# Chunk attention of a streaming-encoder layer: items of one score bank, three sum banks, and query evacuation shared by two engines

## What was changed

An item becomes one unit with one bank: three banks (0, 1, 2) go round for scores, and the scores are written two items ahead of the step instead of one. Bank 3 joins banks 6 and 7 for the sums of the projections, for the length of the stage. Every item now has an exponential of at most 512 columns, so that there are 312 of them. Of a query sum (tiles 1 to 7), ScalarE copies partitions 64 to 127 and VectorE partitions 0 to 63. The points at which side work is placed are counted in the new, smaller items.

```diff
@@ -240,7 +240,7 @@
             cbase.append(len(citems))
             shapes = ((-1,), (-4, 1), (-3, 2), (-2, 3), (0,)) if t else ((0,), (1,), (2,), (3,))
             units = [(t, h, dks) for h in range(8) for dks in shapes]
-            citems += [units[a:a + 2] for a in range(0, len(units), 2)]
+            citems += units
         NC_ = len(citems)
 
         def c_cols(dk):
@@ -256,13 +256,13 @@
             return dks == ((0,) if t else (3,))
 
 
-        c_end = {(t, h): n for n, item in enumerate(citems) for t, h, dks in item if c_last(t, dks)}
+        c_end = {(t, h): n for n, (t, h, dks) in enumerate(citems) if c_last(t, dks)}
 
         def c_ended(n):
             return [th for th, m in sorted(c_end.items()) if m == n]
 
 
-        c_turn = {c_end[t, 2 * i + 1] + 5: (t, i) for t in range(NT) for i in range(4)}
+        c_turn = {c_end[t, 2 * i + 1] + 7: (t, i) for t in range(NT) for i in range(4)}
 
         def blocks(buf, n=128):
             return buf.rearrange("p (a c) -> p a c", c=n)
@@ -308,14 +308,14 @@
         c_steps, job_at, c_order = {}, {}, []
         for t in range(NT):
             n0, n1 = cbase[t], cbase[t + 1] if t + 1 < NT else NC_
-            shorts = [(n0 + 2, n0 + 4, ("sq", t, 0)), (n0 + 3, n0 + 6, ("skv", t, 0))]
+            shorts = [(n0 + 3, n0 + 8, ("sq", t, 0)), (n0 + 5, n0 + 10, ("skv", t, 0))]
             if t > 0:
-                shorts += [(n0 + 5, n0 + 12, ("K0", t - 1, 0)), (n0 + 7, n0 + 14, ("V0", t - 1, 0))]
+                shorts += [(n0 + 9, n0 + 18, ("K0", t - 1, 0)), (n0 + 13, n0 + 22, ("V0", t - 1, 0))]
             if t == NT - 1:
-                shorts += [(n0 + 10, n0 + 15, ("K0", t, 0)), (n0 + 13, n0 + 17, ("V0", t, 0))]
+                shorts += [(n0 + 16, n0 + 26, ("K0", t, 0)), (n0 + 22, n0 + 30, ("V0", t, 0))]
             for n, (a, i) in c_turn.items():
                 if n0 <= n < n1:
-                    shorts.append((n, min(n + 3, n1 - 1), ("T", a, i)))
+                    shorts.append((n, min(n + 5, n1 - 1), ("T", a, i)))
             longs = [(w, t + 1, i) for w, i in JOBS] if t + 1 < NT else []
             total = sum(JOB_MM[j[0]] for j in longs) + sum(JOB_MM[j[0]] for _, _, j in shorts)
             weave(n0, n1, longs, shorts,
@@ -447,16 +447,18 @@
             return 7 if p == 1 else 0
 
         def pe_prog(e):
-            last = [6]
-            user = {6: None, 7: None}
-
-            def two(signal, key, inside=False):
-
-                b = 13 - last[0]
+            spare, last = [6, 7], [6]
+            user = {3: None, 6: None, 7: None}
+
+            def two(signal, key, inside=False, second=None):
+
+                b = spare[(spare.index(last[0]) + 1) % len(spare)]
                 if user[b]:
                     e.wait_ge(*user[b][0].at(user[b][1]))
-                user[b] = (signal, key)
-                if not inside:
+                    if user[b][2]:
+                        e.wait_ge(*user[b][2].at(user[b][1]))
+                user[b] = (signal, key, second)
+                if not inside or len(spare) == 3:
                     last[0] = b
                 table[("bank", signal.name, key)] = b
                 return bank(b)
@@ -574,7 +576,7 @@
                             e.wait_ge(*h2_in[t % 2].at(t))
                             if t == 0:
                                 e.wait_ge(*big_in.at(3))
-                        acc[job] = two(q_row if w == "q" and t else evac, job)
+                        acc[job] = two(evac, job, False, q_row if w == "q" and t else None)
                     if w == "v":
                         lhsT, rhs = hk[:, i * 128:(i + 1) * 128], wbig[:, W_V + k * 512:W_V + (k + 1) * 512]
                     else:
@@ -610,20 +612,19 @@
                     c_t(t, i, inside)
 
             def c_s(n):
-                if n >= 2:
-                    e.wait_ge(*c_exp.at(n - 2))
-                for u, (t, h, dks) in enumerate(citems[n]):
-                    if c_first(t, dks) and h % 2 == 0:
-                        e.wait_ge(*evac.at(("k", t, h // 2)))
-                        if t:
-                            e.wait_ge(*q_row.at(("q", t, h // 2)))
-                    for dk in dks:
-                        c0, c1 = c_cols(dk)
-                        kb = (h // 2) * 1536 + ((4 * t + dk) % 12) * 128
-                        q0 = (t % 2) * 4096 + h * 512
-                        mm = e.matmul(bank(2 * (n % 2) + u)[:, c0:c1], lhsT=cak[:, kb:kb + 128],
-                                      rhs=qx[:, q0 + c0:q0 + c1], start=dk == dks[0], stop=dk == dks[-1],
-                                      skip_group_check=True)
+                if n >= 3:
+                    e.wait_ge(*c_exp.at(n - 3))
+                t, h, dks = citems[n]
+                if c_first(t, dks) and h % 2 == 0:
+                    e.wait_ge(*evac.at(("k", t, h // 2)))
+                    if t:
+                        e.wait_ge(*q_row.at(("q", t, h // 2)))
+                for dk in dks:
+                    c0, c1 = c_cols(dk)
+                    kb = (h // 2) * 1536 + ((4 * t + dk) % 12) * 128
+                    q0 = (t % 2) * 4096 + h * 512
+                    mm = e.matmul(bank(n % 3)[:, c0:c1], lhsT=cak[:, kb:kb + 128], rhs=qx[:, q0 + c0:q0 + c1],
+                                  start=dk == dks[0], stop=dk == dks[-1], skip_group_check=True)
                 mm.then_inc(*c_score.done(n))
 
             def turned(b, rows):
@@ -644,23 +645,23 @@
                 if n == 0:
                     for tl in range(2):
                         e.wait_ge(*ln_read.at(("n2", 3, tl)))
-                for u, (t, h, dks) in enumerate(citems[n]):
-                    if c_first(t, dks) and (t, h) >= (0, 2):
-                        e.wait_ge(*c_o.at((t, h - 2) if h >= 2 else (t - 1, h + 6)))
-                    if c_first(t, dks) and h == 0:
-                        e.wait_ge(*evac.at(("v", t, 3)))
-                    if u == 0:
-                        e.wait_ge(*c_prob.at(n))
-                    for dk in dks:
-                        c0, c1 = c_cols(dk)
-                        v0 = ((4 * t + dk) % 12) * 8 * VW + h * VW
-                        P = half(pbC, 2 * (n % 3) + u)
-                        for c in range(c0, c1, 128):
-                            mm = e.matmul(bank(4 + h % 2)[:, c:c + 65], lhsT=P[:, c:c + 128], rhs=VEc[:, v0:v0 + 65],
-                                          start=c_first(t, dks) and c == 0,
-                                          stop=c_last(t, dks) and dk == dks[-1] and c == 384, skip_group_check=True)
+                t, h, dks = citems[n]
+                if c_first(t, dks) and (t, h) >= (0, 2):
+                    e.wait_ge(*c_o.at((t, h - 2) if h >= 2 else (t - 1, h + 6)))
+                if c_first(t, dks) and h == 0:
+                    e.wait_ge(*evac.at(("v", t, 3)))
+                e.wait_ge(*c_prob.at(n))
+                for dk in dks:
+                    c0, c1 = c_cols(dk)
+                    v0 = ((4 * t + dk) % 12) * 8 * VW + h * VW
+                    P = half(pbC, n % 6)
+                    for c in range(c0, c1, 128):
+                        mm = e.matmul(bank(4 + h % 2)[:, c:c + 65], lhsT=P[:, c:c + 128], rhs=VEc[:, v0:v0 + 65],
+                                      start=c_first(t, dks) and c == 0,
+                                      stop=c_last(t, dks) and dk == dks[-1] and c == 384, skip_group_check=True)
                 mm.then_inc(*c_pv.done(n))
 
+            spare[:] = [3, 6, 7]
             for w, i in JOBS:
                 if (w, i) == ("q", 2):
                     for tl in range(2):
@@ -670,9 +671,10 @@
             e.wait_ge(*pconst.at("qx"))
             e.wait_ge(*const.at("VEc"))
             c_s(0)
+            c_s(1)
             for n in range(NC_):
-                if n + 1 < NC_:
-                    c_s(n + 1)
+                if n + 2 < NC_:
+                    c_s(n + 2)
                 for job, k, inside in c_steps.get(n, ()):
                     c_mm(job, k, inside)
                 if n > 0:
@@ -693,6 +695,7 @@
                         e.wait_ge(*(evac.at(("V0", 7, 0)) if i == 0 else sevac.at(("V", i, 7))))
                         if i == 0:
                             e.wait_ge(*c_exp.at(NC_ - 1))
+                            e.wait_ge(*user[3][0].at(user[3][1]))
                         if i == 1:
                             e.wait_ge(*tabs.at("krows"))
                 for a in range(2):
@@ -805,6 +808,7 @@
                     if k == 3:
                         mm.then_inc(*sproj.done(job))
 
+            spare[:], last[0] = [6, 7], 6
             e.wait_ge(*lat.at((7, "q1")))
             for a in range(2):
                 for k in range(2):
@@ -995,12 +999,10 @@
             def c_move(w, t, i):
                 if w == "q":
                     key = (w, t, i)
-                    q0, b = (t % 2) * 4096 + 2 * i * 512, held(q_row, key)
+                    q0 = (t % 2) * 4096 + (2 * i + 1) * 512
```

(57 more changed lines are left out.)

## What the kernel has to compute

```python
h = modulate(rmsnorm(x, mix_norm), sh2, sc2)
z = h @ w_in      # MLA latents | chunk-attention q, k, v | two branch gates
y_a = mla_attention(q_lat, kv_lat, k_pe_raw, ...) @ w_branch_a
y_b = chunk_attention(ca_q, ca_k, ca_v, rel_bias) @ w_branch_b
merged = sigmoid(gate_a) * y_a + sigmoid(gate_b) * y_b
x = x + g2[:, None, :] * (merged @ w_out)

def chunk_attention(q, k, v, rel_bias):   # 8 heads of 64; chunks of 64 positions
    # every chunk attends to itself and the 8 chunks before it
    s = einsum('bnqhd,bnkhd->bnhqk', q, kb) * 64 ** -0.5 + bias
    s = where(valid, s, -1e30)
    p = softmax(s)
    return einsum('bnhqk,bnkhd->bnqhd', p, vb)
```

## The kernel as it stood

| | |
|---|---|
| time, median of three executions | 3521.79 us |
| the three executions | 3281.06, 3521.79, 3648.64 us |
| the profiled execution's own time | 3293.58 us |
| its span on the slowest core | 3292.1 us |
| spans of the eight cores | 3258.2 to 3292.1 us |
| TensorE matmul busy | 3108.2 us (94%) |
| VectorE busy | 1346.1 us (41%) |
| ScalarE busy | 1422.0 us (43%) |
| first and last score matmul of the chunk stage | 1038.5 and 1423.1 us |

### Profiler output for the unedited kernel

The page is one execution under the profiler, slowest core; times in us unless marked ns, Lnnn a source line. Parts: engine busy times, 40 slices in busy tenths (PEclk is TensorE's granted clock), DMA queues, the critical chain, the costliest instruction groups (busy, mean ns, idle before and its releaser), DMA issues.

```text
span 3292.1 us, 54577 instructions; the slowest of 8 cores (3258.2 to 3292.1 us)
## 1 busy us (share of the span) xinstructions
PE 3108.2 (94%) x19474; PEld 1504.0 (46%) x19474; DVE 1346.1 (41%) x2329; ACT 1422.0 (43%) x1877; POOL 160.0 (5%) x313
## 2 busy tenths in 40 slices
PE   3999999999999888889999998899999999999997
PEld 1444444444444444445555554444444444444443
DVE  4223535424415566632333444533335324433312
ACT  3112423444214656678787775642233224123311
POOL 0000100100002000001111000000001000000101
PEclk9889999999999999999999999999999999999999
DMA  9869666544642101178998526426426633732322
GB/s 254 190 141 214 220 198 191 170 132 134 155 127 74 41 27 40 44 124 140 149 153 149 116 92 215 142 69 207 158 90 178 203 117 111 225 120 87 124 69 87
DMA packets 157236, 450.59 MB, mean 137 GB/s; under 512 B 16048, under 2 KB 48816, under 8 KB 143280
## 3 DMA queue, kind: packets, MB, share of 16 engines
q1 hardware_dynamic: 126752, 354.52, 35.4%
q0 software_dynamic: 30224, 92.59, 15.8%
HBM read 395.44 MB, written 126.35 MB: 158 GB/s over the span
## 4 chain that ended last, share of the span: by engine, by line
PE 84%; DMA 5%; ACT 4%; DVE 3%; issue 3%; SPq 0%; ACTq 0%; DVEq 0%; POOL 0%; POOLq 0%
PE pp L526 36%; PE pp L543 18%; PE pp L703 6%; PE pp L791 6%; PE pp L583 4%; PE pp L757 3%; PE pp L726 3%; PE pp L746 2%; DMA adaw<-wada 1%; PE pp L624 1%; ACT pbM L1059 1%; DMA side<-wbf 1%; DMA zin<-zT 1%; ACT qx L1002 1%; PE pp L780 1%
## 5 line engine op out<-in xcount | busy, mean ns | idle before, releaser
L526 PE MATMUL pp<-hT,ringb 128*128 128x512 bf16 x2816 | 626.1, 380 | 1.2 <-DVE oNm L1397 1.2
L526 PE MATMUL pp<-hT,ring 128*128 128x512 bf16 x2752 | 622.7, 391 | 0.0
L1059 ACT ACTIVATE pbM<-pp 128x1024 bf16<-128x1024 f32 x512 | 517.9, 1024 | 163.9 <-PE pp L703 134.7
L1156 DVE TENSOR_TENSOR act<-sg,pp 128x512 bf16<-128x512 f32 x352 | 241.6, 687 | 808.9 <-PE pp L526 632.8
L905 ACT ACTIVATE sg<-pp 128x512 f32<-128x512 f32 x352 | 208.4, 593 | 779.5 <-PE pp L526 776.4
L526 PEld LDWEIGHTS pp<-hT,ring 128*128 128x128 bf16 x2752 | 275.6, 100 | 345.5 <-issue 89.4
L526 PEld LDWEIGHTS pp<-hT,ringb 128*128 128x128 bf16 x2816 | 275.9, 98 | 334.3 <-issue 3.7
L543 PE MATMUL pp<-act,ringb 128*128 128x512 bf16 x1408 | 308.0, 379 | 0.0
L543 PE MATMUL pp<-act,ring 128*128 128x512 bf16 x1408 | 307.8, 379 | 0.0
L791 PE MATMUL pp<-h,wbig 128*128 128x512 bf16 x1024 | 294.0, 379 | 3.2 <-DVE zs L1373 2.1
L726 PEld LDWEIGHTS pp<-VE,pbM 128*128 128x128 bf16 x4224 | 203.5, 97 | 122.2 <-issue 3.6
(11 more groups left out here) (156 smaller groups left out, 2683.1 us busy)
## 6 DMA issues: line engine op xcount, KB each, us to landing
ringb<-wbf SPq DMA_DIRECT2D x44, 1024.0 KB, 6.0
adaw<-wada SPq DMA_DIRECT2D x72, 512.0 KB, 6.5
ring<-wbf SPq DMA_DIRECT2D x33, 1024.0 KB, 7.2
zT<-zs SPq DMA_DIRECT2D x128, 256.0 KB, 4.6
side<-wbf SPq DMA_DIRECT2D x64, 512.0 KB, 5.6
zin<-zT SPq DMA_DIRECT2D x64, 512.0 KB, 6.3
wbf<-wsrc POOLq DMA_DIRECT2D x92, 256.0 KB, 7.7
ringb<-wbf SPq DMA_DIRECT2D x32, 704.0 KB, 4.1
```

The source lines that it names most:

```text
L526: mm = e.matmul(bank(b + hf), lhsT=R[:, b0:b0 + 128], rhs=hrow(f, k, tl), start=k == 0, stop=k == 7)
L1059: e.activation(out=dst, in_=src[:, :], func=AF.Exp, scale=SCALE_MLA).then_inc(*s_exp.done(n))
L1156: e.tensor_tensor(out=actrow(f, j, tl), in0=half(sgt, s % 2), in1=bank(pair_at(f, p, s) + 1), op=ALU.mult).then_inc(*act_row.done((f, p, s)))
```

## A guess before measuring

TensorE was taken to bound the chunk stage; 21 us of bank waits gone less 3 us for ScalarE in the last tile took 3281.06 to about 3263 us. The stated prediction was 3265 us, range 3235 to 3560 us.

## Measured

The edit saved 0.53% of the run time.

The changed kernel takes 3263.95 us (median of seven executions) beside 3281.06 us before (median of seven); the ratio is 0.9947, 95% interval 0.9931 to 0.9963. That is 3281.06 x 0.0053 = 17 us less, a difference clear of the noise and within 2%. It is read from the one profiled execution of each kernel; that of the changed kernel with two sum banks was taken twice (368.3 us on six cores, 368.2 us on eight).

What follows compares the result with a forecast made beforehand.

Steps and rivals of the forecast that it cites:

- TensorE bounds the stage and only its idle time can be won: Chunk stage, about 390 us: TensorE's matmuls stay unchanged, so at most its idle 60 us, 1.8% of the span, can go.
- about 21 of 32 us of waits would go: Side work's matmuls waiting for a sum bank: a third bank and split query copy remove two thirds of 32 us.
- the four waits counted: Side-work matmuls behind a copy or logarithm emptying one of two banks: 11.1 + 7.7 + 6.8 + 6.3 = 32 us.
- ScalarE pays about 4 us net and mostly off the path: Exponentials in halves cost ScalarE 20 us more; some 16 us return from query copies; off the path except last tile.
- The last tile, for which 3 us were charged: Last tile, without projections: ScalarE's dearer exponentials are on the path, 20 pairs x 0.15 us = 3 us.
- TensorE might be held by shorter distance between the stages of an item: At the scores, two single banks ahead: bursts stall TensorE 0.25 us at 280 items, 70 us, giving about 3330 us.
- the forecast of 18 us less: Whole kernel: 21 us of waits gone less 3 us in the last tile; quickest execution 3281.06 becomes about 3263 us.

## Looking back

### Why the prediction was right, and which of its steps were not

**The main cause of the outcome is the split of the query copy (ScalarE and VectorE each take one half of a query sum out of its bank), not the third sum bank.** The changed kernel is 17 us faster (ratio 0.9947, interval 0.9931 to 0.9963), nearly all of it in the chunk stage, 380.7 to 364.5 us. With the split alone on the kernel before, the stage took 367.0 us and the kernel's ratio was 0.9949 (0.9925 to 0.9973). From there, making the items finer as well (one score bank in place of two) gave 368.2 us, and the third sum bank on top 364.5 us: -13.7, +1.2 and -3.7 us. Taken the other way round, finer items alone gave 383.2 us, with the third bank 375.9 us, and with the split 364.5 us: +2.5, -7.3 and -11.4 us. The split is the largest part in either order; what the third bank is worth depends on it, 7.3 us without the split and 3.7 us with it.

**That TensorE bounds the stage and only its idle time can be won: held.** On the core compared, TensorE was busy 324.20 us before and 324.08 us after; its idle time fell by 14.3 us and the stage by 14.4 us.

**That about 21 of 32 us of waits would go, as they came from the lack of a free sum bank, which a third bank and a shorter query copy would end: the size held, the cause was put wrong in the main.** Over all such waits the trace shows 43.5 us before and 18.6 us after. But with the third bank taken out of the changed kernel, and all else left, they were 19.4 us. With the split alone they were 32.1 us, with finer items alone 30.7 us, but the finer items paid it back elsewhere. What kept the banks was their reader: ScalarE copied a query sum in two instructions of 0.59 us one after the other, behind an exponential, and then had the statistics' logarithm to do. With ScalarE again copying both halves in the changed kernel, 11.4 us of the 16.3 came back in spite of three banks. A wait for a bank does not tell whether banks are few or the one that empties them is late; the line after the arrow (`qx`, `rsl`, both ScalarE's) did tell. One of the four waits counted, 6.8 us behind the copy of the keys, did not go at all (6.7 us after), since that copy is VectorE's and was not changed; the 6.3 us behind VectorE's copy of the latent sums stayed with the split alone and went with the finer items.

The Trainium skill, in "Perfetto Trace Analysis", section "Optimizing Tensor Performance", says that independent matmul groups should rotate through different PSUM banks, so that the emptying of one overlaps the next group's matmuls. By that rule the third bank helps, and it does: 3.7 us here. The idle time named in the trace accounts for less than 1 us of it (18.6 and 19.4 us); the rest appears as busy time of TensorE (324.1 us beside 327.3 us on one core). It is waiting all the same: the profile gives a 512-column matmul 0.38 us, but in the trace its successor can start 0.22 us after it, so that the first 0.16 us of a wait are counted as busy. From start to start, the places where the side work passes on to a statistics matmul or to transposes took 21.4 us with three banks and 25.3 us with two, which is the whole difference of the stage on that core (363.1 and 366.6 us).

**That ScalarE pays about 4 us net and mostly off the path: held.** Its busy time in the stage rose by 5.6 us, from 230.5 to 236.1; an exponential of 512 columns took 0.596 us, where 0.586 was assumed. The last tile, for which 3 us were charged, took 32.1 us after and 31.8 us before on the mean of the eight cores, by the time from the last projection matmul to the last score; on the two cores of each kernel with the least it was 1 to 2 us longer (29.6 and 30.2 beside 28.3 and 28.7 us).

**That TensorE might be held by shorter distance between the stages of an item: named as a danger, given no term in the sum, and it came true at another place.** It was expected at the scores. It came in front of the value product, which waited 3.6 us for VectorE's multiply before and 18.2 us after on the core compared, up to 3.6 us before and 17 to 19 us after on all. Counted in items the scores moved from one ahead to two; counted in time the distance to the value product shrank, as before three slices of side work lay between them and now four of half the size. Taking the values one item later brought this wait down to 5.8 us, which shows the cause; the stage then took 357.5 us, and without the longest wait at the scores 351.6 us beside 362.2 us. So the forecast of 18 us less, beside 16.3 us in the stage and 17 us for the kernel, was near in part by luck, because two misses offset each other: more waiting went than was counted (24.9 us on one core where 21 were put down, and 4.3 us behind the normalization, which were not counted), and 14.6 us of new waiting were left out.

The Trainium skill, in "Perfetto Trace Analysis", section "Optimizing Scalar/DVE Operations", advises that where ScalarE or VectorE is not saturated but causes bubbles on other engines, breaking up instructions may let work be done sooner. These runs agree for one of two cases: finer items alone, with exponentials of half the size, won nothing (383.2 beside 380.7 us), giving half of a copy to the other engine won 13.7 us.

**The range and the point.** The time, 3263.95 us, is 1 us from the 3265 us predicted, and within the range, whose upper end was set by the spread of single executions and not by the mechanism.

### What to carry to other kernels

When matmuls wait for an accumulator bank, look at what the reader was doing just before: if one engine empties it in several instructions in a row, give part of them to another engine before adding a bank. Here that change of a few lines gave 13.7 us of the stage and the extra bank 3.7 us on top of it. Short waits of TensorE can stand in its busy time; when the busy time of two kernels with the same matmuls differs (324.1 and 327.3 us here), compare the matmuls from start to start. When items are made smaller, count the look-ahead in time and not in items: the same number of steps is half the slack, and the waits move to the next hand-over.

### What was not expected of the hardware

Two engines read the same bank at once, in different partitions, at no visible price. In the changed kernel, at one query sum, the timeline of core 3 has:

```profile
1194.25 0.68 DVE L1275 CAST qx<-pp 64x512 bf16<-64x512 f32 x1 [0.43 <-PE pp L585]
...
1194.71 0.59 ACT L1004 ACTIVATE qx<-pp 64x512 bf16<-64x512 f32 x1
```

They overlap by 0.22 us and read partitions 0 to 63 and 64 to 127 of one bank. On this core 22 of the 28 pairs overlap. ScalarE's 28 copies took 0.592 to 0.593 us and VectorE's 0.682 to 0.684 us, overlapping or not. In the kernel before, where no other engine read, the median copy of ScalarE took 0.592 us too. The Trainium skill, in "PSUM — Partial Sum Buffer", section "Terms", says that different quadrants (groups of 32 partitions) of a bank may be accessed at the same time; the trace agrees.

One store of `oBs` near the end of the stage holds ScalarE in a single wait, for up to 9.2 us before, by core, and 1.5 to 5.9 us after (8.1 and 5.9 us on core 7), and the exponentials queue behind it. Most of the spread between cores of one run goes with it: before, the cores lay between 375.8 and 385.5 us, and between 374.9 and 377.7 us without their longest wait at the scores. Why the store is late on some cores stays open.
